# The Mamba-2 scan of a two-layer block, rearranged: exponents taken in PSUM, products written feature-major, the group norm inside the loop over the groups

### What is the reference?

```python
def rmsnorm(x, g):
    y = x * lax.rsqrt(jnp.mean(x * x, axis=-1, keepdims=True) + EPS)
    return y * g
def modulate(x, g, shift, scale):
    return rmsnorm(x, g) * (1 + scale) + shift

# ssd_scan: chunks of 128 tokens, 4 groups of 8 heads, head width 64, state 128
a_cum = jnp.cumsum(dt * a_coef, axis=-1)                 # per head
lmat = jnp.exp(jnp.where(causal, a_cum[..., :, None] - a_cum[..., None, :], -jnp.inf))
cb = jnp.einsum('bclgn,bcsgn->bcgls', cc, bc)
y_diag = jnp.einsum('bcgrls,bcsgrp->bclgrp', cb[:, :, :, None] * lmat, xdt)
chunk_states = jnp.einsum('bclgn,bclgrp->bcgrpn', bc, xdt * decay_end[..., None])
y_off = jnp.einsum('bclgn,bcgrpn->bclgrp', cc, prev) * decay_in   # carried from other chunks
y = y_diag + y_off                                       # forward + flipped backward

# ssd_output
y = y + xs * d_skip[:, None]
y = y.reshape(gshape) * jax.nn.silu(z).reshape(gshape)   # gshape: 4 groups of 512
y = y * lax.rsqrt(jnp.mean(y * y, axis=-1, keepdims=True) + EPS)
return (y.reshape(b, L, D_INNER) * norm_g) @ w_out
```

### What does the change do?

- The scan's loops are unrolled. The decays are spread by four products of a broadcast ACUM column with the identity, so GpSimd no longer builds diagonals. VectorE takes only a minimum, in place in PSUM, one instruction for four heads; ScalarE subtracts through its bias and takes the Exp in PSUM, one instruction for each head.
- The diagonal outputs are written feature-major: for each feature tile one product with the identity brings in the sum of the carried and the skip term, which VectorE has added up in YO, and four 64-row products follow into the same PSUM columns. The transposes go.
- Squares, sums, root and scaling of group g-1 are done inside group g. The output projection takes its units in the order SO_UNITS, which begins with two that read only groups 0 and 1.
- The weights of z are loaded and multiplied before those of dt; the decay sums move behind the second unit of xbc.
- The first norm: VectorE applies gain and shift itself, after all eight tiles are normalised, and the rows of the adaLN weights are loaded after the four first blocks are used (ADA_FIRST is 4), not after one.

```diff
+            for i in range(8):
+                load(U_Z + i, (U_Z + i) % 2, rows(ssd_in, 256 * i))
             load(U_DT, U_DT % 2, rows(ssd_in, DT_OFF, 64))
-            for i in range(8):
-                load(U_Z + i, i % 2, rows(ssd_in, 256 * i))
             for i in range(12):
                 load(U_XBC + i, i % 2, rows(ssd_in, DI + 256 * i))
-            for j in range(4):
-                for h in range(2):
-                    load(U_SO + 2 * j + h, h, ssd_out[:, 8 * h:8 * h + 8, 256 * j:256 * j + 256])
+            for i, (j, h) in enumerate(SO_UNITS):
+                load(U_SO + i, i % 2, ssd_out[:, 8 * h:8 * h + 8, 256 * j:256 * j + 256])
...
+            by_rows(U_Z, U_Z % 2, (0, 1), L, 2, (None, None))
+            for i in range(1, 8):
+                free = [(z_done, 2 * i + t - 3) if i >= 2 else None for t in range(2)]
+                project(U_Z + i, (U_Z + i) % 2, (2 * (i % 2), 2 * (i % 2) + 1), L, free)
...
-            def seg(g, n):
-                pe.wait_ge(rt_ready, 8 * g + n + 1)
-                if g or n >= 2:
-                    pe.wait_ge(sub_ready, 8 * g + n - 1)
-                pe.matmul(psum[:, 5 + n % 2, :], ones, RT[:, n % 2, :],
-                          start=True, stop=True).then_inc(seg_ready, 1)
+            def seg(v):
+                g, u = divmod(v, 4)
+                c, half = divmod(u, 2)
+                for d in range(2):
+                    n = 2 * v + d
+                    if n >= 2:
+                        pe.wait_ge(mm_ready, n - 1)
+                    for h in range(4):
+                        head = REP * g + 4 * half + h
+                        last = pe.matmul(psum[:, 5 + d, h * P:(h + 1) * P],
+                                         ACUM[:, 2 * d + c, head:head + 1].broadcast_to([P, P]), ident,
+                                         start=True, stop=True)
+                    last.then_inc(seg_ready, 1)
...
+            def off(g, c):
+                pe.wait_ge(s0_done, 2 * g + 2)
+                pe.wait_ge(s1_done, 2 * g + 2)
+                for d, state in enumerate(((0, 3), (2, 1))[c]):
+                    last = pe.matmul(psum[:, 2 * c + d, :], CF[:, g, c * P:(c + 1) * P], S[:, state, :],
+                                     start=True, stop=True)
+                last.then_inc(yo_ready, 1)
+            def outputs(g, u):
+                c, half = divmod(u, 2)
+                bank = (4, 7)[c]
+                pe.wait_ge(xd_ready, 6 * g + 3 * c + 3)
+                pe.wait_ge(ys_ready, 4 * g + 2 * c + 2)
+                pe.wait_ge(mm_ready, 8 * g + 2 * u + 2)
+                if u == 0:
+                    pe.wait_ge(cbm_ready, 2 * g + 2)
+                for t in (2 * half, 2 * half + 1):
+                    cols = slice(t * P, (t + 1) * P)
+                    pe.matmul(psum[:, bank, cols], YO[:, 2 * c, cols], ident, start=True, stop=False)
+                    for d in range(2):
+                        for h in range(2):
+                            m = 2 * (t % 2) + h
+                            last = pe.matmul(psum[h * SPD:(h + 1) * SPD, bank, cols],
+                                             XD[:, 2 * c + d, (2 * t + h) * SPD:(2 * t + h + 1) * SPD],
+                                             MM[:, u % 2, d, m * P:(m + 1) * P], start=False, stop=d == 1)
+                last.then_inc(yd_ready, 1)
...
-                def diag(u):
-                    c, half = divmod(u, 2)
-                    pe.wait_ge(mm_ready, 8 * g + 2 * u + 2)
-                    pe.wait_ge(xw_ready, 10 * g + 10)
-                    if u == 0:
-                        pe.wait_ge(s1_done, 2 * g + 2)
-                    for h in range(4):
-                        for d in range(2):
-                            cols = slice((4 * half + h) * SPD, (4 * half + h + 1) * SPD)
-                            last = pe.matmul(psum[:, 2 + c, cols], MM[:, u % 2, d, h * P:(h + 1) * P],
-                                             XD[:, 2 * c + d, cols], start=d == 0, stop=d == 1)
-                    last.then_inc(yd_ready, 1)
...
-                def y_back(c):
-                    pe.wait_ge(y_ready, 2 * g + c + 1)
-                    if c:
-                        pe.wait_ge(yz_ready, 2 * g + 1)
-                    for t in range(4):
-                        last = pe.transpose(psum[:, 7, t * P:(t + 1) * P], YT[:, 0, t * P:(t + 1) * P], ident)
-                    last.then_inc(ytr_ready, 1)
...
+                off(g, 0)
+                off(g, 1)
+                seg(4 * g + 1)
+                outputs(g, 0)
+                if g:
+                    group_sums(g - 1)
+                seg(4 * g + 2)
+                outputs(g, 1)
+                if g:
+                    group_spread(g - 1)
+                seg(4 * g + 3)
+                outputs(g, 2)
...
+                    seg(4 * g + 4)
+                outputs(g, 3)
...
+            out_unit(0)
+            group_sums(3, 7)
+            out_unit(1)
+            group_spread(3, 7)
+            pe.wait_ge(yn_ready, 4)
...
+            def exps(v):
+                g, u = divmod(v, 4)
+                c, half = divmod(u, 2)
+                for d in range(2):
+                    act.wait_ge(min_ready, 2 * v + d + 1)
+                    for h in range(4):
+                        head = REP * g + 4 * half + h
+                        view = psum[:, 5 + d, h * P:(h + 1) * P]
+                        last = act.activation(view, view, ACT.Exp, bias=NAC[:, 2 * d + c, head:head + 1])
+                    last.then_inc(ex_ready, 1)
...
-            for t in range(16):
-                act.wait_ge(yz_ready, 8)
-                act.activation(SQ2[:, t, :], ZS[:, t, :], ACT.Square).then_inc(gsq_ready, 1)
-            for g in range(SG_):
-                act.wait_ge(gms_ready, g + 1)
...
+            def squares_of(g):
+                act.wait_ge(yz_ready, 2 * g + 2)
+                act.activation(SQ2, ZS[:, 4 * g:4 * g + 4, :], ACT.Square).then_inc(gsq_ready, 1)
+            def group_root(g):
+                act.wait_ge(gss_ready, g + 1)
+                act.activation(GRS[:, 0:LB], psum[:, 7 if g == 3 else 3, 0:LB], ACT.Sqrt, scale=1.0 / 512,
+                               bias=const("eps")).then_inc(grms_ready, 1)
...
+            exps(0)
+            states_out(0)
+            for v in range(16):
+                g, u = divmod(v, 4)
+                if v < 15:
+                    exps(v + 1)
+                if g and u == 0:
+                    squares_of(g - 1)
+                elif g and u == 1:
+                    group_root(g - 1)
+                elif u == 2 and g < SG_ - 1:
+                    states_out(g + 1)
+                elif g and u == 3:
+                    normed_high(g - 1)
...
-            pool.wait_ge(ada_done, 1)
+            pool.wait_ge(ada_done, ADA_FIRST)
...
-            def tri(g, n):
-                if g or n >= 2:
-                    pool.wait_ge(seg_ready, 8 * g + n - 1)
-                u, d = divmod(n, 2)
-                c, half = divmod(u, 2)
-                pool.tensor_tensor(RT[:, n % 2, :].rearrange("p (h l) -> p h l", h=4),
-                                   ident.unsqueeze(1).broadcast_to([P, 4, P]),
-                                   ACUM[:, 2 * d + c, bass.ds(g * REP + 4 * half, 4)].unsqueeze(2).broadcast_to([P, 4, P]),
-                                   ALU.mult).then_inc(rt_ready, 1)
...
+            rstd(0, T)
+            dve.wait_ge(rb_ready, TB)
+            for k in range(KD):
+                dve.tensor_tensor(HT[:, k, :], psum[:, 6, :], XT[:, k, :], ALU.mult).then_inc(hn_ready, 1)
+            dve.wait_ge(ada_folded, 4)
+            raw_ = psum[:, 7, 0:32].rearrange("p (t s) -> p t s", s=2)
+            st.step(biased(0, 0, 16, 2, raw_))
+            gains(0, 0, 2).then_inc(mod_ready, 1)
+            dve.wait_ge(mod_ready, 1)
+            for k in range(KD):
+                dve.wait_ge(hn_ready, k + 1)
+                for s in range(2):
+                    cols = slice(s * L, (s + 1) * L)
+                    last = dve.tensor_scalar(HT[:, k, cols], HT[:, k, cols], GAIN[:, 0, k, s:s + 1],
+                                             MOD[:, 0, k, s:s + 1], ALU.mult, ALU.add)
+                last.then_inc(h_ready, 1)
+                if k == 0:
+                    split(0, 0)
+                elif k >= 2:
+                    low(0, k - 2)
+            low(0, KD - 2)
+            low(0, KD - 1)
+            split(0, 1)
...
-                for h in range(4):
-                    last = dve.tensor_scalar(EX[:, n % 2, h * P:(h + 1) * P], psum[:, 5 + n % 2, h * P:(h + 1) * P],
-                                             ACUM[:, 2 * d + c, bass.ds((g + n // 8) * REP + 4 * half + h, 1)], 0.0,
-                                             ALU.subtract, ALU.min)
-                last.then_inc(sub_ready, 1)
...
+            def lowered(v):
+                g, u = divmod(v, 4)
+                c, half = divmod(u, 2)
```

(148 more changed lines are left out.)

384 lines of the change are left out of this document (141 added, 243 removed).

### What does the profiler show before the change?

One profiled execution on the slowest core, in us unless ns is written; L12 is line 12 of the kernel. 1 busy time (PEld: TensorE's weight loads), 2 busy tenths in 40 slices (PEclk: granted clock), 3 DMA queues, 4 the chain that ended last, 5 costly groups with the idle time before them and its releaser, 6 DMA issues.

```text
span 2263.9 us, 26614 instructions
## 1 busy us (share of the span) xinstructions
PE 2095.4 (93%) x9716; PEld 1687.2 (75%) x9716; DVE 1566.5 (69%) x1699; ACT 1109.3 (49%) x1070; POOL 136.2 (6%) x165
## 2 busy tenths in 40 slices
PE   4988899999898899878777999999999999999997
PEld 2774577888786888644477888888888888888886
DVE  2886636663355445566654988888797979888795
ACT  3323433222123333411233777767676777777674
POOL 0000000000110000255200000000000000000000
PEclk8995989999998799987886999999999999999998
DMA  8560024532464242300024999999998999999992
GB/s 311 177 209 0 1 94 156 187 120 93 162 222 144 92 130 76 110 1 1 0 95 166 350 371 325 369 329 370 326 370 322 372 367 327 367 328 367 328 369 106
DMA packets 245157, 487.24 MB, mean 215 GB/s; under 512 B 9056, under 2 KB 85984, under 8 KB 244960
## 3 DMA queue, kind: packets, MB, share of 16 engines
q1 hardware_dynamic: 233568, 444.36, 54.9%
q0 software_dynamic: 11520, 41.95, 5.2%
HBM read 485.23 MB, written 1.05 MB: 215 GB/s over the span
## 4 chain that ended last, share of the span: by engine, by line
PE 86%; DVE 8%; ACT 3%; issue 2%; DMA 1%; SPq 1%; DVEq 0%; ACTq 0%
PE psum L444 24%; PE psum L445 24%; PE psum L446 24%; PE psum L816 1%; PE psum L581 1%; PE psum L875 1%; PE psum L560 1%; DMA buffer<-ada_first 1%; PE psum L831 1%; PE psum L423 1%; PE psum L721 1%; PE psum L707 1%; PE psum L682 1%; PE psum L569 1%; DVE buffer L1565 1%
## 5 line engine op out<-in xcount | busy, mean ns | idle before, releaser
L1719 DVE TENSOR_TENSOR weight_lo<-buffer,weight_hi 128x2048 fp32r<-128x2048 f32 x336 | 769.3, 2290 | 152.2 <-ACT weight_hi L1142 151.9
L1142 ACT ACTIVATE weight_hi<-buffer 128x2048 fp32r<-128x2048 f32 x336 | 644.6, 1919 | 264.9 <-PE psum L446 264.9
L1283 DVE TENSOR_TENSOR dense_lo<-buffer,dense_hi 128x2048 fp32r<-128x2048 f32 x76 | 174.1, 2292 | 271.6 <-ACT dense_hi L954 270.7
L444 PE MATMUL psum<-weight_hi,slots_hi 128*128 128x512 f32 x896 | 356.3, 398 | 0.7 <-ACT slots_lo L1148 0.7
L446 PE MATMUL psum<-weight_hi,slots_lo 128*128 128x512 f32 x896 | 350.5, 391 | 0.0
L445 PE MATMUL psum<-weight_lo,slots_hi 128*128 128x512 f32 x896 | 349.9, 390 | 0.0
L954 ACT ACTIVATE dense_hi<-buffer 128x2048 fp32r<-128x2048 f32 x76 | 145.4, 1913 | 357.2 <-PE psum L446 357.2
L444 PE MATMUL psum<-h_hi,dense_hi 128*128 128x512 f32 (+1 forms) x808 | 304.0, 376 | 14.9 <-DVE h_lo L1265 11.6
L445 PE MATMUL psum<-h_lo,dense_hi 128*128 128x512 f32 (+1 forms) x808 | 305.9, 379 | 0.0
L446 PE MATMUL psum<-h_hi,dense_lo 128*128 128x512 f32 (+1 forms) x808 | 304.0, 376 | 0.0
L446 PEld LDWEIGHTS psum<-weight_hi,slots_lo 128*128 128x128 f32 x896 | 168.9, 188 | 36.2
(11 more groups left out here) (246 smaller groups left out, 2544.4 us busy)
## 6 DMA issues: line engine op xcount, KB each, us to landing
buffer<-moe_w_gate SPq DMA_DIRECT2D x112, 1024.0 KB, 5.1
buffer<-moe_w_up SPq DMA_DIRECT2D x112, 1024.0 KB, 5.2
buffer<-moe_w_down SPq DMA_DIRECT2D x112, 1024.0 KB, 4.9
buffer<-ada_rows POOLq DMA_DIRECT2D x80, 512.0 KB, 4.8
buffer<-ssd_w_in SPq DMA_DIRECT2D x20, 1024.0 KB, 5.2
buffer<-ffn_w_gate SPq DMA_DIRECT2D x11, 1024.0 KB, 5.2
buffer<-ffn_w_up SPq DMA_DIRECT2D x11, 1024.0 KB, 5.1
buffer<-ab_w_in SPq DMA_DIRECT2D x9, 1024.0 KB, 5.2
```

Of the source, the lines that this page charges most:

```text
L444: pe.matmul(dst, wh, xh, start=start, stop=False)
L1142: act.activation(WH[u % PAIRS][:], raw[u % RAWS], ACT.Copy).then_inc(m_hi, 1)
L1283: dve.tensor_tensor(DWL[r][:].rearrange(flat), DRAW[r], DWH[r][:].rearrange(flat).bitcast(F32), ALU.subtract).then_inc(lo_done, 1)
L1719: dve.tensor_tensor(WL[u % PAIRS][:], raw[u % RAWS], WH[u % PAIRS][:].bitcast(F32), ALU.subtract)\
```

### What were the times without the change?

| what | value |
|---|---|
| time, median of 3 runs | 2248.46 us (2241.16 to 2251.42) |
| the profiled execution's own time | 2265.72 us, span 2263.9 us, mean granted TensorE clock 0.934 |
| busy over the span | PE 2095.4 (93%), VectorE 1566.5 (69%), ScalarE 1109.3 (49%), GpSimd 136.2 (6%) |
| chain that ended last | PE 86%, VectorE 8%, ScalarE 3%, issue 2% |
| 950 to 1000 us: busy of PE, VectorE, ScalarE, GpSimd; clock | 35.87, 33.60, 10.46, 35.98; 0.79 |
| 1000 to 1050 us, the same | 39.08, 31.26, 6.57, 27.32; 0.74 |
| 1050 to 1100 us, the same | 38.84, 34.54, 7.10, 23.91; 0.85 |
| 1100 to 1150 us, the same | 27.50, 35.66, 16.63, 5.51; 0.73 |
| 1150 to 1200 us, the same | 48.93, 20.29, 14.34, 0.00; 0.93 |

### Did it help?

Change in run time: -1.5%.

The changed kernel takes 2211.24 us (median of 4 runs, 2205.64 to 2222.24) against 2247.21 us for the kernel before: a ratio of 0.9848 with a 95% interval of 0.9803 to 0.9893, so 24 to 44 us less, 36 between the medians. Its profiled execution took 2212.75 us, with a span of 2210.9 us at a mean granted clock of 0.951. TensorE is busy for 2069.3 us of it, VectorE for 1537.6, ScalarE for 1123.1 and GpSimd for 97.0.

The account below looks back on a forecast made before the run. The prediction took the scan's groups to be bound by TensorE with few waits. Its terms, 24 (loop) + 20 (norm) + 2 (z before dt) + 3 (start), gave 49 us less, taken as 45: 2203 us, range 2183 to 2229.

Parts of the forecast that it names:

- no engine is full in the scan: Scan: groups follow after 44.1 us with no engine full; each unit passes GpSimd, TensorE, VectorE, ScalarE, VectorE and TensorE in turn.
- 36 to 40 us a group, bound by TensorE: Scan loop after the change: estimated length of one group, set by TensorE with few waits.
- 4 to 8 us less than before: Scan loop: saving per group against the 44.1 us read before, some 24 us over four groups.
- 24 less 5: Scan loop: some 24 us saved over four groups, less 5 us that the group norm adds to the loop.
- nearly all of the 25 us behind the loop goes, for 5 inside it: Group norm behind the scan: its 25 us nearly vanish by overlap, less 5 added to the loop; 20 us in the sum.
- The saving booked under the norm: Group norm behind the scan: the 20 us term of the sum, for moving the norm into the loop.
- 44 were forecast for it: Scan and group norm stretch: 24 us from shorter groups and 20 us from the overlapped norm.
- multiplying z before dt: Behind the second norm: z gives TensorE useful products while the norm's tiles arrive, 2 us saved.
- that of the new start: Kernel start: first product waits until 50.55 us; fewer competing transfers and no modulating by ScalarE save 3 us.
- The rival that small products at the half clock would make a group longer than 58 us: Scan: 72 half-clock products and single PSUM banks add 56 us in the loop, about 2275 us; slower overall got 0.03.

### Why was the prediction right in the total, and where its sum was off?

The kernel takes 2211 us where 2203 were forecast, inside the range of 2183 to 2229. The main cause of the gain is the rebuilt loop of the scan. With the norm taken out of the loop, so that only the rebuild is compared, a group takes 29 to 31 us against 37.4 to 39.3 us before (in a second trace of the kernel before, whose time is the median of its timed runs to within 1 us). The loop, from the first carried term to the last gate, takes 113.3 us against 142.4. Four parts of the rebuild carry this together: with diagonals by GpSimd, late state sums, token-major outputs and the difference on VectorE all put back, a group took 37.4 to 37.7 us again, and the kernel 2244.6 us, 0.9979 (0.9957 to 1.0002) of the time before.

That the gain comes through shorter waits between engines more than through less work on one of them is read from traces. TensorE's idle time in the loop falls from 34.2 to 12.8 us; of the 34.2 us, 15.7 were its transposes waiting for VectorE's sums, and the transposes are gone. VectorE has 28 us less to do in the loop (106.6 to 78.5). But with only its differences put back it had 95.8 us, and the loop was no longer (110.0 us).

- **That no engine is full in the scan, so that the waits of the path count, was right.** In a group of 37.6 us TensorE had 28.8 us of work and VectorE 28.6. The rebuild took 5.6 us of TensorE's 8.8 idle us away.
- **36 to 40 us a group, bound by TensorE, was right in size; that this is 4 to 8 us less than before was not.** The changed groups take 31.0, 36.8 and 40.7 us and the last 30.2. But the 44.1 us that they were held against belong to an execution with a clock of 0.77 in the loop; at 0.91 the same group takes 37.6. In that comparison the loop with the norm inside saves 3.7 us (142.4 to 138.7), where 24 less 5 were forecast. Against the first trace (158.2 us for the same loop) it would be 19.5, almost exactly the forecast. This is the largest error of the sum: the row gave the group's length at a low clock, which the timed executions did not share.
- **That nearly all of the 25 us behind the loop goes, for 5 inside it, was right in what vanishes and wrong in its price.** Of 26.4 us between the last gate and the projection nothing is left. But with the norm put back behind, the loop shrank by 26.2 us (138.7 to 112.5), and the whole stretch from the first decays to the first expert was 244.0 us, against 243.5 to 246.1 with the norm inside. The overlap is worth nothing measurable. Inside the loop the norm's sums and spread roots are 10.3 us of TensorE's work, and TensorE waits 12.4 us before them; squares, roots and two loads of ScalarE's tables a group stand between the Exps. A group with the norm leaves TensorE idle for 7.5 us (40.70 less 33.25), one without for 3.2. The saving booked under the norm came from the loop.
- **Two terms were missing.** The head of the loop, from the first decays to the first carried term, takes 16.0 us against 12.6: TensorE waits 6.1 us there for the states that VectorE passes on, against 2.1. The way from the projection's start to the first expert takes 91.3 us against 85.1, since the last norm is in it; with the norm behind the loop it is 85.1 again. Together with the loop (-3.7) and the gap (-26.4) that gives the 20.5 us of the stretch; 44 were forecast for it, 24 of them from the low-clock comparison.
- **The gain of multiplying z before dt, and that of the new start, were sized too small.** With dt first again that stretch was 6.0 us longer than in the changed kernel, 4 to 7 over all traces with z first (2 forecast): the clock was 0.50 for 20 us behind the norm, against 0.87. With the old start the first product came 4.8 us later than in the changed kernel (3 forecast); between the second trace of before and the changed kernel it is 3.3 us.

So the terms added up to 49 us, of which 45 were taken, and 36 were measured, 35 between the traces. One term of the sum was too large by some 24 us and others too small by some 6; 7 us more came in layer 0, for which nothing was forecast, and the experts gave 3 us back. That the total came so near is in part luck: without the 7 us it would be 28. That they belong to the change is not shown: the same code of layer 0 took 680.7 to 689.9 us in nine executions with the new scan, and the two of before took 687.6 and 690.8. The rival that small products at the half clock would make a group longer than 58 us did not come; the longest took 40.7 us at a clock of 0.83.

Three things stay open. The experts, whose code is the same, take 1027.8 and 1027.9 us before and 1030.8 to 1031.8 in eight of the nine other traces (1028.2 in the one with token-major outputs). How the loop's gain divides among the four parts is not settled: one trace each gives 5.6 us for the state sums, 15.3 for the outputs, some 6 for GpSimd's diagonals and -3.0 for the difference, 24 in all against 30.1 together, but in the trace with token-major outputs only 5.0 us were idle time of TensorE, and the medians of the timed runs put no single part above 5 us. The unchanged kernel moved by 14 us between two executions, so neither the shares nor the 6 us over their sum are firm. And the four parts put back brought the old length by other waits than the old ones (TensorE waited 7.8 us for GpSimd's diagonals, against 1.0 before, and 4.0 us before its transposes, against 15.7), so that the old kernel lost its time to just these four, in these shares, is argued and not shown.

### What carries over to other kernels?

Before a stage's length is taken from a trace, look at the granted clock in it and at where that execution lies among the timed ones; a second trace of the unchanged kernel costs little and here moved one stage by 14 us. In a loop where a unit of work visits four engines in turn and none is full, changing one engine's work may move nothing: here single parts moved the median by under 5 us and four together by 25. Comparing idle time beside length tells a wait from a slower clock. Work moved from behind such a loop into it is not free because every engine shows idle time there: it stands in the same queues as the chain, and here it cost as much inside as it had behind.

### What did the runs show of the hardware?

- VectorE's product of two SBUF operands, 128x512, took 1013 ns on average in the first trace of before (967 to 1096 us) and 953 ns with VectorE's difference into SBUF put back, both with GpSimd at work on SBUF for part of the time. In that second kernel 12 of the scan's 32 products ran with GpSimd idle and took 681 to 693 ns; the 20 that overlapped with GpSimd's work took 684 to 1525 ns, 1105 on average. With one operand in PSUM it took 681 ns in the changed kernel, beside GpSimd's work too (673 to 692 ns), and the pass of the states (L1629), with both operands in SBUF, took 693 ns where GpSimd was idle. The Trainium skill, SBUF — State Buffer, "SBUF: two separate sides", says that a VectorE operation with two SBUF inputs and a GpSimd operation that reads SBUF share a port pair, and that the one that comes second waits for the whole of the other; these rows agree in direction. Even so, what that cost VectorE did not set the loop's length, which was 110.0 us with these products and 113.3 without. Groups of VectorE's instructions with the difference put back, 958 to 1046 us:

```profile
L1657 DVE TENSOR_TENSOR buffer<-buffer,buffer 128x512 f32<-128x512 f32 x23 | 21.5, 953 | 0.6
...
L1629 DVE TENSOR_TENSOR buffer<-buffer,buffer 128x512 f32<-128x512 f32 x6 | 4.2, 693 | 5.1 <-ACT buffer L1138 5.1
```

- Each change between Sqrt and Exp on ScalarE in the scan has a table load of 1.28 us in its rows. The Trainium skill, ScalarE: Activation LUTs, "What ACT_TABLE_LOAD costs", gives 1283 ns for the load and about 1380 ns more for a drain. The trace has the load with the same length, but no room for such a drain: the load below starts 0.03 us behind the last Exp (1038.95 and 1.11 us long), and the root follows it at once. With the norm inside the loop the kernel does it twice in three of the groups. The timeline of ScalarE of the kernel after shows one pair around a root:

```profile
1038.95 1.11 ACT L1137 ACTIVATE psum<-psum,buffer 128x128 f32<-128x128 f32 x4 [0.38 <-DVE psum L1652]
1040.09 1.28 ACT L1156 ACT_TABLE_LOAD   x1
1041.38 0.26 ACT L1156 ACTIVATE buffer<-psum,buffer 128x2 f32<-128x2 f32 x1
1041.66 1.28 ACT L1137 ACT_TABLE_LOAD   x1
```
